# Causal mask by GpSimd after the exponential, division from a raw copy, transposes regrouped, in a hybrid decoder layer

## The edit

The bias tile and its matmuls go. Instead GpSimd zeroes the upper half of each diagonal block in `pt` after the exponential (`affine_select`, two blocks at a time where they lie evenly), and the PV matmuls of a turn wait for it. They come four turns behind the scores instead of three, and there are six `pt` buffers instead of five. At the close of a chunk VectorE copies bank 6 raw into SBUF, which frees the bank; the reciprocal and the multiply follow one turn later from that copy. The transposes of the next head are spread over ten turns in portions of two to four; their groups of eight end in turns 1, 7, 11 and 15. GpSimd's products of `w_out` with the gate move to VectorE, to eight turns of heads 11 and 12, and the first two loads of `w_up` move from behind these products to the beginning of the attention stage, the third to its end.

```diff
--- before.py
+++ after.py
...
@@ -83,7 +85,6 @@
     ones_f = sb(CA.take(512), 128, F32)
     ident_b = sb(CA.take(256), 128, BF16)
     ones_b = sb(CA.take(256), 128, BF16)
-    tribias_b = sb(CA.take(256), 128, BF16)
     modfm = sb(CA.take(192), 48, F32)
     ab1 = sb(CA.take(64), 16, F32)
     ab2 = sb(CA.take(64), 16, F32)
@@ -157,11 +158,13 @@
     B3 = Alloc(hnT_o, slab_o)
     qt = [sb(B3.take(4096), 2048, BF16) for _ in range(2)]
     kt = [sb(B3.take(4096), 2048, BF16) for _ in range(2)]
-    NPT = 5
-    pt = [sb(B3.take(2048), 1024, BF16) for _ in range(NPT - 1)]
-    pt.append(sb(t2_o + 3 * 4096, 1024, BF16))
+    NPT = 6
+    pt = [sb(B3.take(2048), 1024, BF16) for _ in range(4)]
+
+    pt += [sb(t2_o + 8192 + 2048 * q_, 1024, BF16) for q_ in range(2)]
     oN = [sb(B3.take(4096), 2048, BF16).rearrange("p (i d) -> p i d", i=NT) for _ in range(2)]
     assert B3.p <= slab_o
+    o_raw = [sb(t2_o + 12288 + 1040 * q_, 260, F32).rearrange("p (q d) -> p q d", q=4) for q_ in range(2)]
     OT_O = (LIMIT - 8 * T * 2) // 64 * 64
     oT = sb(OT_O, 8 * T, BF16).rearrange("p (k t) -> p k t", k=8)
 
@@ -258,7 +261,7 @@
     assert len(HEAD_BANKS) == 34
     SLOTS = 17
     NSL = 16 * SLOTS
-    LOOK = 3
+    LOOK = 4
 
     chunk_end = {}
     for b_, parts in enumerate(HEAD_BANKS):
@@ -282,13 +285,32 @@
         for job in PVJ[n]:
             first_job.setdefault((n // SLOTS, job[2]), job)
 
-    TJ = {}
-    for hg in range(15):
-        for grp in range(4):
-            TJ[SLOTS * hg + (3, 5, 8, 13)[grp]] = (hg + 1, grp)
+
+    T_TURNS = [(0, 0, 4), (1, 4, 8), (3, 8, 10), (5, 10, 13), (7, 13, 16), (10, 16, 20),
+               (11, 20, 24), (13, 24, 27), (14, 27, 29), (15, 29, 32)]
+    TJ = {SLOTS * hg + q_: (hg + 1, t0, t1) for hg in range(15) for (q_, t0, t1) in T_TURNS}
     TURNS = max(TJ) + 1
 
-    t_before = {n: sum(1 for n_ in TJ if n_ < n) + 4 for n in TJ}
+
+    DIAG = []
+    for n in range(NSL):
+        offs = []
+        for b_ in range(2):
+            o_ = b_ * 512
+            for (c, j) in HEAD_BANKS[2 * (n % SLOTS) + b_]:
+                if j >= 4 * c:
+                    offs.append(o_)
+                o_ += min(512, 512 * (c + 1) - 128 * j)
+        DIAG.append([])
+        while offs:
+            a_ = offs.pop(0)
+            b_ = offs[0] if offs and 2 * offs[0] - a_ <= 1024 else None
+            if b_ is not None:
+                offs.pop(0)
+            DIAG[n].append((a_, b_))
+    MASKED = list(itertools.accumulate(len(d) for d in DIAG))
+
+    WOUT_AT = {SLOTS * h_ + q_: p_ for p_, (h_, q_) in enumerate(itertools.product((11, 12), (2, 7, 12, 16)))}
 
     def span(c, j):
         q0 = max(512 * c, 128 * j)
@@ -371,8 +393,8 @@
     q0_ps, q0_sb, gate_ps, gate_sb = S("q0_ps"), S("q0_sb"), S("gate_ps"), S("gate_sb")
 
     qk_ps, qk_sb = S("qk_ps"), S("qk_sb")
-    s_ps, p_sb, pv_ps = S("s_ps"), S("p_sb"), S("pv_ps")
-    den_sb, o_sb = S("den_sb"), S("o_sb")
+    s_ps, p_sb, msk_sb, pv_ps = S("s_ps"), S("p_sb"), S("msk_sb"), S("pv_ps")
+    o_sb, den_sb, on_sb = S("o_sb"), S("den_sb"), S("on_sb")
     oT_in = [[S(f"oT_in{q_}{c}") for c in range(4)] for q_ in range(2)]
     wout_sb = S("wout_sb")
 
@@ -412,7 +434,7 @@
                     e.dma_start(out=x1[:, i, :], in_=x_t[i]).then_inc(x_in[i], 16)
             for c in range(4):
 
-                e.wait_ge(o_sb, 4 * (2 * pr + 1) + c + 1)
+                e.wait_ge(on_sb, 4 * (2 * pr + 1) + c + 1)
                 e.dma_start_transpose(out=oT[:, pr, c * 512:(c + 1) * 512].rearrange("p (i t) -> p i t", i=4),
                                       in_=oN[pr % 2][:, 4 * c:4 * c + 4, :].rearrange("p i d -> p (i d)")
                                       ).then_inc(oT_in[pr % 2][c], 16)
@@ -440,15 +462,11 @@
         e.dma_start(out=wch[0], in_=win_v[:, 0]).then_inc(wch_in[0], 16)
         e.memset(ident_f, 1.0).then_inc(k_pool, 1)
         e.memset(tri_f, 1.0).then_inc(k_pool, 1)
-        e.memset(res1, 0.0).then_inc(k_pool, 1)
         e.wait_ge(k_pool, 1)
         select(ident_f, ALU.is_equal, 0.0, -1, 1).then_inc(k_pool, 1)
         e.wait_ge(k_pool, 2)
         select(tri_f, ALU.is_ge, 0.0, 1, -1).then_inc(k_pool, 1)
-        e.wait_ge(k_pool, 3)
-        select(res1, ALU.is_ge, NEG, 1, -1).then_inc(k_pool, 1)
-        e.wait_ge(k_pool, 6)
-        e.tensor_copy(out=tribias_b, in_=res1).then_inc(k_pool, 1)
+        e.wait_ge(k_pool, 4)
         e.tensor_copy(out=ident_b, in_=ident_f).then_inc(k_pool, 1)
         e.memset(ones_f, 1.0).then_inc(k_pool, 1)
         e.memset(ones_b, 1.0).then_inc(k_pool, 1)
@@ -561,15 +579,22 @@
                         rope(n - 3)
                     if n - 3 in gain_ord:
                         gain(n - 3)
-        for p_ in range(8):
-            e.wait_ge(wout_in[p_ % 2], 16 * (p_ // 2 + 1))
-            if p_ == 0:
-
-                e.wait_ge(pv_ps, 8 * SLOTS)
-                e.wait_ge(mod_sb, 12)
-            e.tensor_tensor(out=woutb[:, p_, :], in0=stage[p_ % 2], in1=gtb[:, 0:1024], op=ALU.mult).then_inc(wout_sb, 1)
-        for m in range(3):
-            e.dma_start(out=wupb[m], in_=wup_v[:, m]).then_inc(wup_in[m], 16)
+
+        for n in range(NSL):
+            if n == 4:
+                for m in range(2):
+                    e.dma_start(out=wupb[m], in_=wup_v[:, m]).then_inc(wup_in[m], 16)
+            if DIAG[n]:
+                e.wait_ge(p_sb, n + 1)
+            for (a_, b_) in DIAG[n]:
+                if b_ is None:
+                    select(pt[n % NPT][:, a_:a_ + 128], ALU.is_ge, 0.0, 1, -1).then_inc(msk_sb, 1)
+                else:
+                    two = pt[n % NPT][:, a_:2 * b_ - a_].rearrange("p (b c) -> p b c", b=2)[:, :, 0:128]
+                    e.affine_select(out=two, in_=two, pattern=[[0, 2], [1, 128]], compare_op=ALU.is_ge, fill=0.0, base=0,
+                                    channel_multiplier=-1).then_inc(msk_sb, 1)
+        e.wait_ge(pv_ps, NSL)
+        e.dma_start(out=wupb[2], in_=wup_v[:, 2]).then_inc(wup_in[2], 16)
         for uc, (m, half) in enumerate(UNITS):
             m2 = uc // 2 + 2
             if uc % 2 == 0 and 3 <= m2 < NM:
@@ -599,21 +624,15 @@
                         last = mm(pb[:, jj:jj + 1], buf[:, k, jj * 128:(jj + 1) * 128], scb16[:, k:k + 1], k == 0, k == 7)
             return last
 
-        def qk_transposes(hg, grp):
+        def qk_transposes(hg, t0, t1):
 
             QS, KS, VS, W, h = head_cfg(hg)
-            src = QS if grp // 2 == 0 else KS
-            if hg == 8 and grp == 0:
-
-                e.wait_ge(gain_sb, 32)
-                e.wait_ge(pads, 14)
-                e.wait_ge(cum_sb, 27)
-            for s_ in range(8):
-                last = e.transpose(out=pbank_bf(7)[0:W, s_ * 128:(s_ + 1) * 128],
-                                   in_=src[:, (grp % 2) * 8 + s_, h, 0:W], identity=ident_b)
-            last.then_inc(qk_ps, 1)
-
-        e.wait_ge(k_pool, 15)
+            for t_ in range(t0, t1):
+                last = e.transpose(out=pbank_bf(7)[0:W, (t_ % 8) * 128:(t_ % 8 + 1) * 128],
+                                   in_=(QS, KS)[t_ // 16][:, t_ % 16, h, 0:W], identity=ident_b)
+            return last
+
+        e.wait_ge(k_pool, 12)
         e.wait_ge(k_dve, 2)
         for it in FRONT:
             if it[0] == "A":
@@ -690,7 +709,7 @@
                     e.wait_ge(pads, 12)
                 else:
                     e.wait_ge(qk_sb, grp)
-                qk_transposes(0, grp)
+                qk_transposes(0, 8 * grp, 8 * grp + 8).then_inc(qk_ps, 1)
             elif it[0] == "G1":
                 i = it[1]
                 t = i - 8
@@ -733,21 +752,29 @@
                     o_ = 0
                     for (c, j) in HEAD_BANKS[2 * s_ + b_]:
                         q0, N = span(c, j)
-                        diag = j >= 4 * c
                         last = mm(bank[:, o_:o_ + N], kT[0:W, j * 128:(j + 1) * 128], qT[0:W, q0:q0 + N],
-                                  True, not diag)
-                        if diag:
-                            last = mm(bank[:, o_:o_ + 128], ident_b, tribias_b, False, True)
+                                  True, True)
                         o_ += N
                 last.then_inc(s_ps, 1)
             if n in TJ:
-                e.wait_ge(qk_sb, t_before[n])
-                qk_transposes(*TJ[n])
+                hg, t0, t1 = TJ[n]
+                if hg == 8 and t0 == 0:
+
+                    e.wait_ge(gain_sb, 32)
+                    e.wait_ge(pads, 14)
+                    e.wait_ge(cum_sb, 27)
+                if t0 % 8 == 0:
+                    e.wait_ge(qk_sb, 4 * hg + t0 // 8)
+                last = qk_transposes(hg, t0, t1)
+                if t1 % 8 == 0:
+                    last.then_inc(qk_ps, 1)
             m = n - LOOK
             if 0 <= m < NSL:
                 hg = m // SLOTS
                 VS, h = head_cfg(hg)[2], head_cfg(hg)[4]
                 e.wait_ge(p_sb, m + 1)
+                if DIAG[m]:
```

(30 more changed lines are left out.)

## What the kernel has to compute

```python
def hybrid_layer(x, c, ...):             # per core: 2048 tokens, D_MODEL 1024, 16 heads of 64
    sh1, sc1, gt1, sh2, sc2, gt2 = jnp.split(silu(c) @ w_ada + b_ada, 6)
    hn = rms_norm(x, g_mix) * (1.0 + sc1) + sh1
    proj = hn @ w_in                     # q, k, v of 8 MoBA and 8 FoX heads, forget logits
    # MoBA: QK-norm, partial rope; causal attention in which a query sees its own block of 256 keys
    #   and its top 3 past blocks
    # FoX: QK-norm; s = q.k * scale + cum[q] - cum[k], causal, softmax
    #   s = jnp.where(k_pos <= q_pos, s, NEG_INF); p = softmax(s); o = p @ v
    x = x + gt1 * (o @ w_out)
    hn = rms_norm(x, g_ffn) * (1.0 + sc2) + sh2
    u = causal depthwise conv of width 3 over hn @ w_up, + conv_b
    a, val = jnp.split(u, 2, axis=-1)
    return x + gt2 * ((silu(a) * val) @ w_down)
```

## Baseline

| | |
|---|---|
| time, median of 3 (lowest to highest) | 1079.32 us (1076.16 to 1100.35) |
| profiled execution, its own time | 1083.49 us |
| its span on the slowest core (all cores) | 1082.0 us (1072.4 to 1082.0) |
| TensorE busy | 1010.1 us (93%) |
| VectorE busy | 633.4 us (59%) |
| ScalarE busy | 566.7 us (52%) |
| GpSimd busy | 243.6 us (23%) |
| attention stage, first to last exponential | 276.0 to 539.0 us |
| granted TensorE clock, mean of each core | 0.979 to 0.987 |

### Its profile

How to read it: one execution, slowest core, us unless ns; L and a number is a source line. 1 busy time by engine, 2 the same in 40 slices (tenths; PEclk the granted TensorE clock), 3 DMA queues, 4 the chain that set the end, 5 groups by cost and what they waited for, 6 DMA issues and landing times.

```text
span 1082.0 us, 21826 instructions; the slowest of 8 cores (1072.4 to 1082.0 us)
## 1 busy us (share of the span) xinstructions
PE 1010.1 (93%) x7646; PEld 543.4 (50%) x7646; DVE 633.4 (59%) x969; ACT 566.7 (52%) x762; POOL 243.6 (23%) x288
## 2 busy tenths in 40 slices
PE   0599999999899999999999989999999999999998
PEld 0345555444667666666555534444444444444443
DVE  1467334677453323323155669994797649875985
ACT  3377334444899999999744535430345104411530
POOL 1124456423000000340000024430133103320330
PEclk9999999999899999999699989999999999999999
DMA  8974447402011110486500034320142203320315
GB/s 236 288 195 121 78 80 118 79 1 40 2 22 22 22 17 18 109 163 171 151 7 1 1 78 92 67 40 18 44 116 37 39 1 88 70 39 1 78 75 237
DMA packets 35081, 82.75 MB, mean 76 GB/s; under 512 B 19488, under 2 KB 19488, under 8 KB 32544
## 3 DMA queue, kind: packets, MB, share of 16 engines
q1 hardware_dynamic: 29648, 55.13, 17.0%
q0 software_dynamic: 5328, 26.23, 14.8%
HBM read 94.99 MB, written 8.39 MB: 96 GB/s over the span
## 4 chain that ended last, share of the span: by engine, by line
PE 77%; DVE 9%; issue 6%; DMA 4%; ACT 2%; SPq 1%; DVEq 0%; ACTq 0%
PE psum L589 67%; PE psum L760 7%; DVE arena L1219 5%; DMA arena<-w_ada 4%; DVE arena L961 2%; PE psum L612 2%; PE psum L638 1%; PE psum L804 1%; ACT arena L916 1%; ACT arena L884 1%; DVE arena L1038 0%; DVE arena L1166 0%; DVE arena L1210 0%; PE psum L702 0%; ACT arena L857 0%
## 5 line engine op out<-in xcount | busy, mean ns | idle before, releaser
L589 PE MATMUL psum<-arena 128*128 128x512 bf16 (+9 forms) x4638 | 903.4, 345 | 59.1 <-DVE arena L1010 38.2
L589 PEld LDWEIGHTS psum<-arena 128*128 128x128 bf16 (+3 forms) x4638 | 390.7, 99 | 462.9 <-issue 90.7
L916 ACT ACTIVATE arena<-psum 128x1024 bf16<-128x1024 f32 x272 | 252.9, 1077 | 11.2 <-PE psum L589 9.9
L1219 DVE SCALAR_TENSOR_TENSOR arena<-psum,arena 128x1023 f32<-128x1023 f32 (+1 forms) x176 | 224.6, 1279 | 32.7 <-ACT arena L953 22.6
L961 DVE TENSOR_TENSOR arena<-psum,arena 128x1024 f32<-128x1024 f32 (+7 forms) x254 | 174.1, 701 | 111.1 <-PE psum L589 94.6
L583 POOL TENSOR_TENSOR arena<-arena 128x1024 bf16<-128x1024 f32 x44 | 107.9, 2453 | 448.7 <-ACT arena L919 238.9
L953 ACT ACTIVATE arena<-psum,arena 128x1024 f32<-128x1024 f32 x88 | 105.8, 1202 | 84.7 <-PE psum L589 69.7
L760 PEld LDWEIGHTS psum<-arena 128*128 128x128 bf16 x2176 | 100.0, 99 | 52.4 <-issue 18.9
L760 PE MATMUL psum<-arena 128*128 128x65 bf16 x2176 | 113.9, 196 | 7.1 <-DVE arena L961 5.8
L952 ACT ACTIVATE arena<-psum 128x2 f32<-128x2 f32 x44 | 7.6, 172 | 184.8 <-PE psum L589 179.5
L1166 DVE RECIPROCAL arena<-psum 128x4 f32<-128x4 f32 x64 | 11.7, 183 | 150.2 <-PE psum L760 150.0
(11 more groups left out here) (89 smaller groups left out, 385.4 us busy)
## 6 DMA issues: line engine op xcount, KB each, us to landing
arena<-x SPq DMA_DIRECT2D x32, 512.0 KB, 12.7
arena<-w_up POOLq DMA_DIRECT2D x22, 512.0 KB, 5.2
arena<-w_down SPq DMA_DIRECT2D x22, 512.0 KB, 3.7
arena<-w_ada SPq DMA_DIRECT2D x4, 2048.0 KB, 31.3
arena<-w_ada POOLq DMA_DIRECT2D x8, 1024.0 KB, 10.6
out<-arena SPq DMA_DIRECT2D x15, 512.0 KB, 2.7
arena<-w_in POOLq DMA_DIRECT2D x6, 1024.0 KB, 11.3
arena<-w_out SPq DMA_DIRECT2D x8, 512.0 KB, 4.0
```

The costliest lines, as they stand in the source:

```text
L589: return e.matmul(out, lhsT=lhsT, rhs=rhs, start=start, stop=stop)
L916: e.activation(out=pt[n % NPT], in_=psum[:, ((n + 2) % 3) * 1024:((n + 2) % 3) * 1024 + 1024], func=AF.Exp).then_inc(p_sb, 1)
L1219: return e.scalar_tensor_tensor(out=cbuf[:, c_lo:c_hi], in0=src, scalar=cw[:, q_, ch:ch + 1], in1=cbuf[:, c_lo:c_hi], op0=ALU.mult, op1=AL ...
```

## On the chip

The edit saved 0.56% of the run time.

| | before | after |
|---|---|---|
| time, median | 1081.5 us | 1073.69 us |
| ratio of the times, with its 95% interval | | 0.9944 [0.9928, 0.996] |
| profiled execution, span of the slowest core | 1082.0 us | 1071.7 us |
| its cores, lowest to highest span | 1072.4 to 1082.0 us | 1066.9 to 1071.7 us |

The change makes the kernel 0.56% faster, 6 us (0.0056 x 1081.5). The forecast was 4 us.

The account below looks back on a forecast made before the run. ScalarE's exponentials were taken to bind the attention stage at full clock, TensorE at half clock. Gains of 2.5 and 3 us less 1.5 us of costs made 4 us: 1075 us, between 1067 and 1085.

Parts of the forecast that it names:

- 256 mask matmuls: Attention stage, TensorE: removing them saves about 0.055 us each, 14 us in all, nearly all hidden under ScalarE's exponentials.
- The term at full clock: Attention stage at full clock: 2.5 us come back from the 4 us or so that ScalarE idles there.
- The term at half clock: Both ends of the attention stage, with TensorE at half clock: 3 us come back, since a mask costs double there.
- The rival: Attention stage: less occupied TensorE drops its clock in other heads; three heads cost 19 us; slower by over 2%: 0.06.
- The last select: GpSimd's final select of some eleven a head: the only one that shows, costing about 0.7 us.
- The eight products of `w_out` on VectorE: Weight multiplies on VectorE in the attention stage: delay an eviction here and there, costing under 1 us.

## Looking back

### Why the prediction was right in its sum and wrong in some of its terms

**The main cause.** It is the raw copy: bank 6 is free after 0.43 us instead of 0.77 us (reciprocal, gap and multiply). Put alone into the kernel before, it gives 0.9967 [0.9953, 0.9981], about 3.6 of the 6 us, and it does both things that the full change does: ScalarE's idle time ahead of turn 9, 0.33 us in most heads, goes to 0 in most, and TensorE's clock no longer falls in the last head. The mask moved to GpSimd alone (with the products of `w_out` on VectorE, as in the change) gives 1.0005 [0.9989, 1.002], with the idle time and the falls still there. And with the division put back into the bank the otherwise changed kernel takes 1104.77 us, a ratio of 1.0199 [1.0121, 1.0277]. The falls follow the same line in the profiled executions: in the three kernels that divide out of the bank and have no transposes in the last head (before, mask alone, change without the raw copy) 4, 4 and 8 of 8 cores fell to 1.2 GHz in the last head for 13.7 to 20.5 us; in the five with the raw copy none of 40 did there while exponentials ran.

**What the masks add.** The prediction said that the 256 mask matmuls, 14 us of TensorE's time, are nearly all hidden behind ScalarE. That is right: the mask alone gained nothing. With the raw copy in place they are worth something: the changed kernel has 0.9944 without them and 0.9978 [0.9946, 1.001] with them back on TensorE, about 3.7 us, though these intervals overlap.

**The term at full clock (2.5 us of some 4 us of idle time) had the right mechanism.** On core 0 ScalarE's idle time in heads 1 to 14 fell from 5.0 to 2.2 us, and in 300 to 510 us 228 exponentials start where 225 did. The gain is larger than the term: all of the 5.0 us came back, and the 2.2 us are new, a cost that is told below.

**The term at half clock (3 us) had the wrong mechanism; this is the step that failed.** The prediction took the clock fall of the last head as given and reckoned that each mask costs double in it. In truth the fall went away. On cores 1, 3, 4, 6 and 7 that is worth 5 to 7 us, the difference between 261 to 263 and 256.4 us from the first to the last exponential of the kernel before; and a half-clock stretch at the beginning of the stage, where the other part was to come from, became longer, 10.2 instead of 6.8 us on six cores and 13.7 us on core 7, the slowest after the change. That the sum came out near all the same is in part luck: 4 us forecast, 6 us measured, of which the trace gives about 3 us to a core that had no fall (on core 0 4 us in the stage less 0.7 us behind it) and the rest to the falls that the slowest cores no longer have.

**The rival, that with less to do TensorE's clock would fall in more heads, did not come true, but it was no idle thought.** With the masks gone and the bank still held, the falls of the last head became longer (up to 20.5 us instead of 17.1) and more frequent: over all executions compared, a core's mean granted clock was 0.981 or less, as a fall of 17.1 us leaves it, in 33 of 56 cases against 27 of 104 of the kernel before in the same rounds, and in 1 of 80 of the changed kernel. With the transposes moved away as well, every core fell. What goes with the clock that stays up in the changed kernel is that the waits of the last head shrank: before, TensorE stood for 0.37, 0.67 and 0.61 us within 5 us (core 0), after, for at most 0.29 us while it has scores to write (core 3). Between 300 and 505 us it waits more for VectorE than before (14.1 instead of 4.9 us on core 0), and waits of 1.24 us in heads 11 and 12 brought no fall, so the length of a single wait does not decide it. That its own idle time brings the fall was shown from the other side: the kernel before with four groups of useless transposes in the last head lost the long falls on all cores, with more work on TensorE. The Trainium skill, "TensorE: Matmul & The Clock Gate", section "A second HAM failure mode: psum-queue depth-cycling", tells of an engine that idles briefly between groups of matmuls often enough for its clock to move between its two levels; the trace agrees: ahead of the falls on cores 1, 3 and 7 of the kernel before no single wait was above 0.67 us. Not every fall was of this kind: core 4 also stood for 1.19 us and core 6 for 2.12 us ahead of theirs, without waiting for anything that the profile shows.

**The costs.** The last select was to show with 0.7 us: from the last exponential's start to the end it is 542.5 us before and 543.2 us after on core 0, so 0.7 us; on core 7, the slowest, it is 544.9 us, with a fall of 3.4 us right behind the last exponential. There are ten selects a head, not eleven. The eight products of `w_out` on VectorE were to delay an eviction here and there and cost under 1 us. The mechanism was right, the size too small: ScalarE lost 1.1, 0.8 and 0.2 us in heads 11, 12 and 13, 2.2 us in all, in heads where it lost 1.1 us before and where nothing else is lost now. Core 0 of the changed kernel shows how, in head 11:

```profile
454.88 1.21 DVE L988 TENSOR_TENSOR arena<-arena 128x1024 bf16<-128x1024 f32 x1
456.01 0.41 DVE L1193 COPY arena<-psum 128x260 f32<-128x260 f32 x1
...
456.57 0.53 PE L787 MATMUL psum<-arena 128*128 128x65 bf16 x12 [1.23 <-DVE arena L1193]
...
457.96 2.86 ACT L943 ACTIVATE arena<-psum 128x1024 bf16<-128x1024 f32 x3 [1.00 <-PE psum L614]
```

A chunk closes while VectorE is at a product of 1.21 us, the raw copy stands behind it, TensorE waits 1.23 us for the bank, and the exponential of turn 10 is late by 1.1 us. Head 12 has the same wait of 1.24 us at 473.3 us. The selects are not needed for it: with the masks back on TensorE, so without any select, heads 11 and 12 lose the same 1.1 and 0.8 us at turn 10.

Two selects were stretched by the products, but ScalarE did not feel it; of core 0 one of them:

```profile
463.40 7.50 ACT L943 ACTIVATE arena<-psum 128x1024 bf16<-128x1024 f32 x8
...
465.53 1.78 POOL L594 TENSOR_SCALAR_AFFINE_SELECT arena<-arena 128x256 bf16<-128x256 bf16 x1 [0.27 <-ACT arena L943]
465.83 1.21 DVE L988 TENSOR_TENSOR arena<-arena 128x1024 bf16<-128x1024 f32 x1
...
467.80 0.40 PE L787 MATMUL psum<-arena 128*128 128x65 bf16 x8 [0.60 <-POOL arena L460]
```

A select that takes 0.41 us elsewhere takes 1.78 us beside the product, and TensorE waits 0.60 us for the one behind it, while eight exponentials run on without a gap. The Trainium skill, "SBUF — State Buffer", section "SBUF: two separate sides", says that VectorE and GpSimd share a pair of ports which one holds for a whole instruction, and counts VectorE operations with two SBUF inputs among those that contend for it. The trace agrees that one is held while the other runs, in both directions: with the raw copy alone in the kernel before, VectorE's multiply of 0.42 us took 1.87 us beside a GpSimd product of 2.35 us. By the same section of the Trainium skill the one that starts first has the ports; the measurement differs for the select above, which is recorded 0.30 us ahead of the product and was the one that was held.

**What of the change is not needed.** The fourth turn of lead: with three the changed kernel has 0.9926 [0.9903, 0.9949]; the whole change has 0.9944 [0.9928, 0.996]. The spreading of the transposes: with groups of eight one turn behind the closes it has 0.9911 [0.9879, 0.9944]; the groups cover the copy (TensorE waits 3.2 instead of 14.1 us for it), and the half clock at the beginning of the stage lasts 6.8 us. Each of the two undone brings ScalarE's loss in heads 11 and 12 from 1.9 to about 0.5 us. Whether either makes the kernel faster than the whole change is not shown: the intervals overlap, and core 0 takes 545.0 and 545.4 us behind its last exponential, where it took 543.2 us.

**What stays open.** How much of the step from 0.9967 (raw copy alone) to 0.9944 is the masks and how much the products of `w_out`, which in the raw-copy kernel stay on GpSimd, with falls of 6.8 or 10.2 us on four cores in heads 11 to 13, was not separated. The useless transposes in the last head, which took the long falls away, moved the time by only 0.13% [-0.04%, 0.31%]. Their trace shows stops of TensorE of 1.13 and 1.40 us on the two slowest cores; what causes such stops, which the kernel before has too (1.19 and 2.12 us), is not shown, nor how much of the missing gain they explain.

### What to carry to other kernels

Where several turns share one accumulator bank, count the time from the last matmul into it to its release, not the work of the engine that releases it: 0.34 us less of it gained 0.33%, and 14 us of matmuls less gained nothing. For the same reason keep long work off the engine that frees the bank at the turns where chunks close: a product of 1.21 us ahead of the raw copy cost 1.1 us. When a transfer of work leaves an engine with gaps, ask what stood in those gaps: transposes behind a close covered the division, and with them moved away and the division not shortened the kernel took 1104.77 us. And look at all cores: a loss that only some of them have, here a clock fall in the one head without transposes, sets the time of the slowest.

### What was not expected of the hardware

- The granted clock fell to half without any long wait: TensorE was busy for 2.96 of 4 us in the stretch where the fall began on core 3 before, and for 2.67 of 4 us on core 0 with the mask alone; no single wait ahead of these two falls was above 0.67 us. Cores with the same program and nearly the same waits differed: cores 1, 3 and 7 fell in the last head, cores 0, 2 and 5 did not.
- VectorE and GpSimd can stretch each other's short instructions fourfold, when both read SBUF: 0.41 to 1.78 us for a select, 0.42 to 1.87 us for a multiply. The long product beside them kept its time (1.21 us on VectorE, 2.35 us on GpSimd). In the kernel before, the same multiply read bank 6 and took at most 0.43 us from 441 to 475 us, beside the same products.
- Exponentials of 1,024 columns follow each other at 0.917 us whatever their recorded duration says (median 1.07 us before, 1.28 us after on core 0).
